# One step of ScalarE moved down its queue: the samples' values are spread behind the sigmoid of the gate's first chunk

**Profiler page.** The page is one execution under the profiler, slowest core; times in us unless marked ns, Lnnn a source line. Parts: engine busy times, 40 slices in busy tenths (PEclk is TensorE's granted clock), DMA queues, the critical chain, the costliest instruction groups (busy, mean ns, idle before and its releaser), DMA issues.

```text
span 1030.9 us, 20565 instructions
## 1 busy us (share of the span) xinstructions
PE 1020.1 (99%) x7915; PEld 970.1 (94%) x7915; DVE 713.0 (69%) x1282; ACT 418.7 (41%) x844; POOL 18.2 (2%) x45
## 2 busy tenths in 40 slices
PE   9999999999999999999999999999999999999998
PEld 8999999999999978889999999999999999997886
DVE  6899677677776926762858778585877858586355
ACT  7444333333333624443345443433534343383222
POOL 1000000000000000000000000000000000000000
PEclk9999999999999999999999999999999999999999
DMA  8002121112112253322213221221322123153064
GB/s 254 22 22 82 42 82 41 41 52 70 41 41 61 102 169 115 123 82 56 56 54 85 63 54 50 69 72 46 82 61 59 45 70 75 54 178 109 26 243 168
DMA packets 130368, 82.96 MB, mean 80 GB/s; under 512 B 37781, under 2 KB 121702, under 8 KB 130326
## 3 DMA queue, kind: packets, MB, share of 16 engines
q1 hardware_dynamic: 112438, 73.39, 23.8%
q10 hardware_dynamic: 17888, 8.98, 3.0%
HBM read 64.72 MB, written 13.44 MB: 76 GB/s over the span
## 4 chain that ended last, share of the span: by engine, by line
PE 84%; DVE 7%; ACT 4%; issue 4%; DMA 0%; ACTq 0%; DVEq 0%
PE bank L749 28%; PE bank L692 24%; PE bank L837 14%; PE bank L717 4%; PE bank L1092 3%; PE bank L931 2%; PE bank L1041 1%; PE bank L1048 1%; ACT kv_stacked L1517 1%; PE bank L1050 1%; DVE arena L2246 1%; PE bank L819 1%; PE bank L1035 1%; PE bank L854 1%; PE bank L953 1%
## 5 line engine op out<-in xcount | busy, mean ns | idle before, releaser
L692 PE MATMUL bank<-reg_a,wsplit 128*128 128x352 f32 x2304 | 380.5, 324 | 0.0
L692 PEld LDWEIGHTS bank<-reg_a,wsplit 128*128 128x128 f32 x2304 | 368.7, 188 | 1.3
L749 PE MATMUL bank<-reg_a,wsplit 128*128 128x264 f32 x1344 | 165.6, 284 | 0.0
L749 PEld LDWEIGHTS bank<-reg_a,wsplit 128*128 128x128 f32 x1344 | 164.1, 188 | 0.1
L749 PE MATMUL bank<-reg_b,w_ring 128*128 128x264 f32 x1008 | 124.6, 284 | 0.0
L749 PEld LDWEIGHTS bank<-reg_b,w_ring 128*128 128x128 f32 x1008 | 123.3, 188 | 0.0
L837 PE MATMUL bank<-reg_b,reg_a 128*128 128x512 f32 x288 | 69.3, 396 | 0.0
L837 PEld LDWEIGHTS bank<-reg_b,reg_a 128*128 128x128 f32 x288 | 53.7, 188 | 12.6 <-issue 0.4
L1950 DVE TENSOR_TENSOR arena<-arena,bank 128x264 f32<-128x264 f32 x84 | 34.7, 426 | 34.2 <-PE bank L749 33.1
L1313 ACT ACTIVATE arena<-bank 128x264 f32<-128x264 f32 x84 | 32.2, 390 | 54.7 <-PE bank L749 50.0
L1291 ACT ACTIVATE w_ring<-wraw 128x512 fp32r<-128x512 f32 x42 | 26.1, 632 | 69.1 <-PE bank L749 69.0
(11 more groups left out here) (297 smaller groups left out, 1482.8 us busy)
## 6 DMA issues: line engine op xcount, KB each, us to landing
wraw<-in_w_in SPq DMA_DIRECT2D x64, 512.0 KB, 4.2
first_x<-in_x_prompt SPq DMA_DIRECT2D x8, 512.0 KB, 6.9
wraw<-in_w_out SPq DMA_DIRECT2D x8, 512.0 KB, 4.0
w_out_raw<-in_w_out SPq DMA_DIRECT2D x8, 512.0 KB, 4.6
arena<-in_w_out SPq DMA_DIRECT2D x8, 512.0 KB, 5.9
arena<-in_x_prompt SPq DMA_DIRECT2D x8, 512.0 KB, 3.5
x_scratch<-arena SPq DMA_DIRECT2D x8, 512.0 KB, 2.6
arena<-arena SPq DMA_DIRECT2D x128, 32.0 KB, 1.9
```

Source lines behind the costliest of these rows:

```text
L692: mm = nc.tensor.matmul(bank[b][:, 0:CH], w[wi][:, k, :], rhs[hi], start=(k == 0 and i == 0), stop=(k == KT - 1 and i == 2))
L749: mm = nc.tensor.matmul(bank[banks[q]][:, 0:QT], w[wi][:, k, :], B_OP[name][hi][:, k, q * QT:(q + 1) * QT], start=(start and k == 0 and i ...
```

**Old kernel.**

- median of 3 runs: 1033.17 us (1033.15 to 1033.42)
- the profiled execution: 1033.0 us
- its span, first to last instruction: 1030.9 us
- PE busy: 1020.1 us, 99% of the span
- PE weight loads busy: 970.1 us, 94%
- VectorE busy: 713.0 us, 69%
- ScalarE busy: 418.7 us, 41%
- mean granted TensorE clock: 0.999

**Reference program.**

```python
proj = h @ w_in                               # 1056 x 1024 by 1024 x 4096
q, fpre, inp, z = jnp.split(proj, 4, axis=-1)
q = silu(q) * HEAD_DK ** -0.5
log_f = logaddexp(log(lb), log1p(-lb) + log_sigmoid(fpre)); k = -expm1(log_f)
# for each of 8 heads of 128, S is 128 x 128:
#   S_t = diag(f_t) S_{t-1} + k_t^T v_t,   o_t = q_t S_t
o = rms_norm(o, g_onorm)
y = (o * silu(z)) @ w_out
```

**Modification.** In the loop, ScalarE calls `spread_values` no longer in step 1 but in step 3. The last head is left as it is.

```diff
                     else:
                         if last is not None:
                             turn_hi(last)
-                        spread_values(h)
+                elif s == 3 and not final:
+                    spread_values(h)
                 elif s == 5:
                     act.wait_ge(PR.sem, PR.at(h, "kst"))
```

**Forecast.** TensorE, busy 99% of the span, was taken to bound the kernel. Removing its wait at L963 over seven heads gave 1033.0 - 5.6 = 1027.4, or 1027.6 us for the median, range 1026.5 to 1029.6 (8 in 10).

**Outcome.** New time over old: 0.9949, so faster.

The changed kernel takes 1027.82 us in the median (1027.62 to 1028.52, 6 runs), the kernel before 1033.17 (1033.03 to 1033.42, 6 runs). The ratio is 0.9949, with a 95% interval from 0.9939 to 0.9959. That is 5.35 us less; 5.6 were forecast. A second set of runs of the same changed kernel gave 1027.70 against 1033.10.

The account below looks back on a forecast made before the run.

Parts of the forecast that it names:

- The place: TensorE waits at L963 for VectorE's L2261, late by 2.4 us of waiting for two sigmoids behind the spreading.
- ScalarE's new times: In head h = 2, q2's sigmoid at 619.57, weight copy 619.9, z0's sigmoid 623.41, spreading 623.8 to 626.25.
- VectorE: In head h = 2, L2237 comes 2.56 us earlier, at 625.26, and L2261 ends at 629.07.
- The margin at L974: L2233 ends at 632.3 and L974 comes at about 633.1, with 0.6 us or more in hand; no new stop.
- The rival that something else takes part of the gain: L974 held up by L2233, losing 0.3 us in each of seven heads: 1029.7; or only 3.6 gained: 1029.5; 15 in 100.
- The rival of side-by-side work: ScalarE's moved work slows VectorE's chain to `vs` beside it; a slowing of 3 us gives 1036.2; 2 in 100.
- The size of the gain: At L963, 0.80 to 0.93 us a head, the latter taken; 5.6 us over seven heads.
- The matmuls' measure: The stop at L963 by TensorE's matmul row: 0.63 us a head, 3.6 in all, giving 1029.5.
- The case of more than the sum: At L963 the first load's overlap also comes back, 0.14 in each of seven heads: 6.6 us, 1026.6; 15 in 100.
- The last head: Nothing is moved in it; it begins 5.6 us earlier, and taking the gain back would show the prediction wrong.

Follow-up runs that it names:

- the last experiment: Changed kernel with TensorE's samples' scores (L959) put ahead of the keys' transposition (L963): 1029.91 us, 2.2 us slower than the changed kernel.

**Why the prediction was right.**

- **The place.** TensorE idled in each head at L963 because of L2261, and that because of two sigmoids. Shown: the waits are gone after the change, they come back in part with z0's sigmoid late (3.2 us) and with six of eight in front (1.8 us), and the spreading doubled in front costs 17.0 us, where the added work takes 7 times 2.46, 17.2.
- **ScalarE's new times.** Sigmoid of q2 0.3 us behind its group, weight copy without a new wait, spreading with no idle time of its own. All as written. The times in the prediction are those of the old trace; the changed one is 1.05 us ahead in head h = 2.
- **VectorE.** L2237 was to start 0.8 us behind the end of L2323: it does so by 0.78 (623.42 to 624.20). L2261 was to end 1.66 us before L963 loads: 1.67 (628.01 to 629.68).
- **The margin at L974.** 0.6 us or more was the thinnest of the sum; L2234 now ends at 631.19, 0.95 before L974. The rival that something else takes part of the gain had its place there, and it didn't come.
- **The rival of side-by-side work.** It did not come. The earlier trace rows do not say what ScalarE did beside each L1735, but this does: VectorE's longest product of that stretch took 2.35 us with ScalarE idle and 2.37 with the weight copy beside it. First row the kernel before, second the changed one:

```profile
620.23 2.35 DVE L2368 TENSOR_TENSOR arena<-arena 128x2112 f32<-128x2112 f32 x1
```

```profile
619.16 2.37 DVE L2369 TENSOR_TENSOR arena<-arena 128x2112 f32<-128x2112 f32 x1
```

- **The size of the gain.** Here the step was a little off. I priced the stop by the weight loads' idle time, up to 0.92 a head, 5.6 in all. A head gave back 0.85 (4.39 less 3.54), the first one 0.2, and 5.3 in all. The idle time of 0.92 is gone, but the 0.21 in front of L959 is new: in the stopped case L959's load came 0.26 after L963's (631.68 to 631.94), in the running case it comes 0.36 after it (629.68 to 630.04), so part of what the stop had cost is paid there now. The other two kernels with a stop say the same. From one L1000 load to the next a head takes 59.58 us with the spreading one step earlier and 59.34 with six of eight in front, against 59.11 in the changed kernel: 0.47 and 0.23 us more, where the weight loads' idle time at L963 is 0.53 and 0.30 (3.2 and 1.8 over six heads). In the kernel before it is 0.84 against some 0.90. The idle time is too large by 0.05 to 0.07 each time. The matmuls' measure, 0.63 a head and 3.6 in all, was too small by a third, and with six of eight in front the matmuls' list has no wait at L963 at all. The page "Perfetto Trace Analysis" of the Trainium skill, section "Per-instruction lifecycle", calls the reported end of a TensorE instruction computed and not observed; the trace agrees for the matmuls: 5.35 measured against 3.6 by their row and 5.6 by that of the weight loads. The case of more than the sum, 6.6, did not come.
- **The last head.** It began 5.3 us earlier and kept all of it: its own stops are as before (0.6 us at L931).

**What to carry to other kernels.**

In an in-order queue look at what stands behind a waiting instruction, not at how long it waits: here 40 us of waiting, 5.7 in each of seven heads, hid in each head a delay of 2.4 us that two short sigmoids caused VectorE, and of that 5.3 us in all reached the engine that bounds. Before moving such a step, find the latest point at which its result is wanted and count the slack there from both sides; here it was 2.6 us behind z0's sigmoid, and doubling the step's work, which cost 17 us at the old place, cost nothing that could be told at the new one. For the price of a stop on TensorE take the distance between the weight loads on both sides of it, in a stopped and in a running instance, rather than the idle time in front of it.

**What the runs showed of the hardware.**

Between tiles of the same 128 columns a weight load follows at once on the one before, while the matmul ahead is still running by its recorded (modelled) end: L963's load starts 0.03 us before the end of L692's loads. The same holds for L1000's load of 96 columns behind L692's of 128 (0.04 before their end). But the first load of 64 columns behind L692 or L963, both of 128, comes 0.21 to 0.23 us after the last load; it was 0.12 where L963 itself had been held up (631.82 to 631.94 in the kernel before) and 0.12 behind L963 in the last experiment. Back from 64 columns to 128 it is 0.04 there (L959 to L963). A gap of 0.22 also stands in front of L985 in each of the eight heads (1.7 us in the list above), a load of 128 columns in 96 rows behind loads of 8 columns, in all kernels of this document alike. So not every change of width costs something; the step from 128 to 64 columns between small products cost 0.1 to 0.2 us of TensorE's time here, and exchanging two instructions in seven heads 2.2 us. That the width is the reason is the likeliest reading of these places and not shown by a run that changes it alone.
